# Two instead of three places for split weights from the twelfth unit on, the third becoming two load slots

## What was changed

From the 23rd split slab on (`NARROW_FROM` = 22, after eleven units of two slabs) the splits go around two places. The third place holds its last split slab, number 20 (slab 83), and `RING_OF` then opens it as two load slots after slab 83, where it opened after slab 173 before; the other two places open after slabs 173 and 176 (before: 176 and 170). The splits of unit slabs from there on stand 0.1 us ahead of the moment that their place is freed in the order of steps, instead of 0.1 us behind it; where that moment is the end of a key unit, they come ahead of its `k_take`.

```diff
+NARROW_FROM = 2 * (HEADS + 3)
+PLACE = [i % SPLITS if i < NARROW_FROM else i % 2 for i in range(len(SPLIT_SLABS))]
+IN_PLACE_BEFORE = [max((j for j in range(i) if PLACE[j] == PLACE[i]), default=None) for i in range(len(PLACE))]
+RING_OF = {place: max(w for w, i in SPLIT_NO.items() if PLACE[i] == place) for place in range(SPLITS)}
...
-RING_OF = {SPLIT_NO[ROWS_AT[i]] % SPLITS: ROWS_AT[i] for i in range(XT_SLABS - SPLITS, XT_SLABS)}
...
-        elif kind == "rows" and n >= SPLITS - 1:
-            place = (DONE_US[ROWS_AT[0] - 1 if n < SPLITS else ROWS_AT[n - SPLITS]] + 0.2,) * 2
+        elif kind == "rows" and n >= 2:
+            place = (DONE_US[SPLIT_SLABS[IN_PLACE_BEFORE[i]]] + 0.2,) * 2
         else:
-            freed = DONE_US[SPLIT_SLABS[i - SPLITS]]
-            place = (max(freed, DONE_US[w - SPLIT_LEAD]) + 0.1,) * 2
+            freed = DONE_US[SPLIT_SLABS[IN_PLACE_BEFORE[i]]]
+            place = (max(freed, DONE_US[w - SPLIT_LEAD]) + (-0.1 if kind == "unit" and i >= NARROW_FROM else 0.1),) * 2
...
-                        split = SPLIT_NO[w] % SPLITS
+                        split = PLACE[SPLIT_NO[w]]
...
-                if at >= SPLITS:
-                    sc.wait_ge(slab_used, SPLIT_SLABS[at - SPLITS] + 1)
-                sc.copy(w_hi[:, at % SPLITS, :], slot(("w", w))).then_inc(w_hi_ready, 1)
+                if IN_PLACE_BEFORE[at] is not None:
+                    sc.wait_ge(slab_used, SPLIT_SLABS[IN_PLACE_BEFORE[at]] + 1)
+                sc.copy(w_hi[:, PLACE[at], :], slot(("w", w))).then_inc(w_hi_ready, 1)
...
-                dve.tensor_tensor(w_lo[:, at % SPLITS, :], slot(("w", w)), w_hi[:, at % SPLITS, :].bitcast(F32),
+                dve.tensor_tensor(w_lo[:, PLACE[at], :], slot(("w", w)), w_hi[:, PLACE[at], :].bitcast(F32),
```

## The computation

```python
h = rms_norm(x, norm_g[l])
proj = jnp.einsum('bsd,de->bse', h, w_in[l])                 # 512 x 2048 by 2048 x 10240
q, k, v, g_attn, xr, g_lru, m_attn, m_lru = jnp.split(proj, split_points, axis=-1)
q = rms_norm(q.reshape(B, S, ATTN_HEADS, HEAD_DIM), q_norm_g[l])
k = rms_norm(k.reshape(B, S, ATTN_HEADS, HEAD_DIM), k_norm_g[l])
ya = moba_attention(q, k, v).reshape(B, S, ATTN_WIDTH) * jax.nn.silu(g_attn)
xr = causal_depthwise_conv(xr, conv_w[l], conv_b[l])
yb = rg_lru(xr, lru_wr[l], lru_br[l], lru_wi[l], lru_bi[l], lru_lambda[l]) * jax.nn.silu(g_lru)
ua = jnp.einsum('bse,ed->bsd', ya, w_up_attn[l])
ub = jnp.einsum('bse,ed->bsd', yb, w_up_lru[l])
merged = jax.nn.sigmoid(m_attn) * ua + jax.nn.sigmoid(m_lru) * ub
x = x + jnp.einsum('bsd,de->bse', merged, w_out[l])
pg = jax.nn.sigmoid(jnp.einsum('bsd,de->bse', rms_norm(x, ple_norm_g[l]), w_ple_gate[l]) + b_ple_gate[l])
x = x + jnp.einsum('bsk,kd->bsd', p[l], w_ple[l]) * pg
```

## Baseline

| what | value |
|---|---|
| time, median of 3 runs | 499.41 us (498.38 to 500.0) |
| profiled execution | 500.6 us; span of the slowest core 499.1 us, of all cores 494.1 to 499.1 us |
| TensorE matmul busy | 466.5 us (93%) |
| VectorE, ScalarE, GpSimd busy | 37%, 37%, 9% |
| DMA queue q1 | 146.28 MB, 87.3% of 16 engines' span |
| chain that ended last | PE 84%, DMA 10% (stages<-w_slabs), SyncE's queue 3% |
| granted TensorE clock, by core | 0.991 to 0.999 |

### Profiler output for the unedited kernel

How to read it: one execution, slowest core, us unless ns; L and a number is a source line. 1 busy time by engine, 2 the same in 40 slices (tenths; PEclk the granted TensorE clock), 3 DMA queues, 4 the chain that set the end, 5 groups by cost and what they waited for, 6 DMA issues and landing times.

```text
span 499.1 us, 6521 instructions; the slowest of 8 cores (494.1 to 499.1 us)
## 1 busy us (share of the span) xinstructions
PE 466.5 (93%) x2209; PEld 270.2 (54%) x2209; DVE 186.2 (37%) x214; ACT 182.3 (37%) x232; POOL 46.8 (9%) x65
## 2 busy tenths in 40 slices
PE   1979999999999999999999999999999999999663
PEld 1756656665566556556556556438888733333111
DVE  2757747656573833521441015281110011100101
ACT  4765187665767560150250032353232100012100
POOL 1620133222322120000000000000000000000000
PEclk9989999999999999999999999999999999999999
DMA  7979997796669769978779899999999999999993
GB/s 210 311 227 305 340 319 241 221 323 253 226 249 302 274 220 315 359 242 302 271 223 302 280 319 337 329 336 344 339 326 341 332 343 341 349 345 341 348 314 130
DMA packets 33448, 147.62 MB, mean 296 GB/s; under 512 B 3844, under 2 KB 4996, under 8 KB 25992
## 3 DMA queue, kind: packets, MB, share of 16 engines
q1 hardware_dynamic: 32408, 146.28, 87.3%
q10 hardware_dynamic: 1008, 0.92, 0.7%
HBM read 146.66 MB, written 0.52 MB: 295 GB/s over the span
## 4 chain that ended last, share of the span: by engine, by line
PE 84%; DMA 10%; SPq 3%; DVE 1%; issue 0%; ACT 0%; DVEq 0%; ACTq 0%
PE bank L664 33%; PE bank L654 12%; PE bank L655 11%; PE bank L656 11%; DMA stages<-w_slabs 10%; PE bank L677 3%; PE bank L690 3%; PE bank L678 3%; PE bank L679 3%; SPq L561 3%; PE bank L705 1%; PE bank L772 1%; PE bank L774 1%; PE bank L773 1%; PE bank L793 1%; PE bank L797 1%
## 5 line engine op out<-in xcount | busy, mean ns | idle before, releaser
L654 PE MATMUL bank<-act,w_hl 128*128 128x512 f32 x256 | 105.3, 411 | 14.5 <-DVE act L1013 10.9
L655 PE MATMUL bank<-act,w_hl 128*128 128x512 f32 x256 | 101.6, 397 | 0.0
L656 PE MATMUL bank<-act,w_hl 128*128 128x512 f32 x256 | 101.2, 395 | 0.0
L664 PE MATMUL bank<-stages,x_own 128*64 128x512 f32 x396 | 92.1, 600 | 0.0
L654 PEld LDWEIGHTS bank<-act,w_hl 128*128 128x128 f32 x256 | 49.0, 192 | 45.5 <-issue 36.0
L1006 DVE TENSOR_TENSOR w_hl<-stages,w_hl 128x1024 fp32r<-128x1024 f32 x37 | 46.1, 1253 | 61.7 <-ACT w_hl L836 61.4
L656 PEld LDWEIGHTS bank<-act,w_hl 128*128 128x128 f32 x256 | 49.1, 192 | 10.9
L655 PEld LDWEIGHTS bank<-act,w_hl 128*128 128x128 f32 x256 | 49.3, 192 | 9.6 <-issue 0.2
L836 ACT CAST w_hl<-stages 128x1024 fp32r<-128x1024 f32 x37 | 38.2, 1040 | 39.5 <-DMA stages<-w_slabs 17.0
L664 PEld LDWEIGHTS bank<-stages,x_own 128*64 128x64 f32 x396 | 25.7, 136 | 49.5 <-issue 49.5
L1082 DVE SCALAR_TENSOR_TENSOR xc<-xr_pad,cols,xc 128x512 f32<-128x512 f32 x32 | 27.3, 852 | 3.9 <-DVE xr_pad L1073 1.4
(11 more groups left out here) (205 smaller groups left out, 490.5 us busy)
## 6 DMA issues: line engine op xcount, KB each, us to landing
stages<-w_slabs SPq DMA_DIRECT2D x132, 512.0 KB, 7.1
stages<-w_pairs SPq DMA_DIRECT2D x21, 1024.0 KB, 24.3
late_stages<-w_pairs SPq DMA_DIRECT2D x11, 1024.0 KB, 21.0
lru_stages<-w_pairs SPq DMA_DIRECT2D x7, 1024.0 KB, 20.1
ring_stages<-w_pairs SPq DMA_DIRECT2D x6, 1024.0 KB, 24.2
lru_stages<-w_slabs SPq DMA_DIRECT2D x10, 512.0 KB, 6.7
stages<-xT SPq DMA_DIRECT2D x8, 512.0 KB, 12.2
late_stages<-w_slabs SPq DMA_DIRECT2D x8, 512.0 KB, 9.6
```

The lines of the kernel that those rows point to most:

```text
L654: pe.matmul(dst, hi, act[:, k, 0, :], start=k == 0, stop=False)
L655: pe.matmul(dst, hi, act[:, k, 1, :], start=False, stop=False)
L656: mm = pe.matmul(dst, lo, act[:, k, 0, :], start=False, stop=k == KC - 1)
L664: mm = pe.matmul(dst[a * OWN:(a + 1) * OWN, :], own, slab[:, a * SEQ:(a + 1) * SEQ], start=k == 0, stop=last)
```

## On the chip

The kernel now needs 0.65% more time.

The changed kernel took 502.66 us (502.38 to 503.13), the kernel before in the same rounds 499.52 us. The ratio is 1.0065, with a 95% interval of 1.0048 to 1.0082: 3.2 us slower. The prediction was 497.9 us, with a range that ended at 500.2. In some executions one die runs slower than the other, and ratios and intervals leave these out, while a median in the experiments may include some.

A forecast was written before the change was run, and what follows sets the result against it. Bound by TensorE until about 285 us, while loads wait for slots, then by the saturated DMA. Sum: 499.4 - 3.1 + 1.8 = 498.1 us, put at 497.9 as the stall may be smaller; range 495.7 to 500.2.

The forecast's parts named there:

- the take would come late and TensorE stall: At the scores after the twelfth unit: copy and subtract come before take and square, so TensorE stalls for 1.8 us.
- the DMA is saturated from 285 us to the end: From the opening of the late slots: DMA at full rate, so loads 1.05 MB further ahead land 3.1 us earlier.
- nothing is given back in the rows stage: From the rows stage on: the slot count equals that of before, so the 3.1 us gain stays whole.
- The prediction's own rival: Lead lost in the rows stage or by badly pairing slot order, while the stall remains: 501.2 us; chance of slower 0.13.
- the second stall is free: After the fourteenth unit: the same stall falls into the saturated DMA stretch and costs nothing.
- TensorE would not wait for weights with two places: At the splits: a whole slab of unit work plus two gaps is left, so no wait for weights.
- TensorE runs without a gap until 285 us: Until about 285 us: TensorE is busy throughout and the loads wait for slots, DMA busy 0.80 from 225 to 250 us.

## Review

### Why the prediction was wrong

The main cause of the measured outcome is two stalls of TensorE of 1.5 us each, at the score matmuls after the twelfth and the fourteenth unit, because with two places a split that stands ahead of the key take has to wait for the end of the same unit. Undoing this order alone, with the early slots kept, gave 499.6 us, the time of the kernel before (ratio 0.9996). The two stalls alone, without the early slots, gave 503.1 against 500.3 us, a ratio of 1.0053. And the early slots, which should have paid for the stalls, gave nothing back, as a wait in SyncE's queue used up their lead.

- **That the take would come late and TensorE stall was right.** Forecast were a copy, a subtract, take and square one after the other and a stall of 1.8 us after the twelfth unit. Measured were 1.48 us of waiting, the first load into the late slots went out 1.6 us later, counted from the first scores (81.4 instead of 79.8 us, core 5), and the fourth scores came 3.4 us later for the two stalls together (117.7 instead of 114.4 us from the first scores to the fourth).
- **That the DMA is saturated from 285 us to the end, so that 1.05 MB more of lead take 3.1 us off, was the step that failed.** The lead came: with the early slots and without the stalls the cores had 1.0 MB more 100 us after the first scores. It did not last: 140 us after them they were level with the kernel before. SyncE issues its loads in order, and between two of them stands the load of x1 (the core's own part of x, which takes the place of the keys) with its wait for the fourth scores. From about 309 us (core 5) it issued nothing for 11 us, in both kernels. Before, the transfers in flight lasted just that long. After, with more of them done earlier and the scores later, the DMA stood idle for 2.2 to 5.1 us at a stretch on every core, and the lead was spent there. From the fourth scores to the last landing it took 173.3 us before and 172.9 us after. The kernel before had that wait too, with 10.4 us of it, while its DMA was busy for 0.97 of the time from 300 to 325 us; a busy share says nothing of what a lead will meet. With that load moved to a point where its wait is long over, the lead was still 1.3 MB at 140 us. Then the early slots brought 1.5 us by the times (ratio 0.9977 against 1.0007 for the kernel before with the same move, each to about 0.0015) and 0.8 us by the last landings of the traces.
- **That nothing is given back in the rows stage** was also wrong, though it did not matter in the change itself, as the lead never got that far. With the load of x1 moved, the queue ran out of slots from 385 to 392 us, the DMA share fell to 0.79 and 0.72 in two stretches of 5 us, and of 1.1 MB ahead only 0.3 MB were left. So the equal number of slots gave the lead back there. The prediction's own rival (the lead is lost while the stall stays, 501.2 us) was the case that came, with another place of the loss and a second stall on top.
- **That the second stall is free** does not fit the sum: with both stalls alone the time rose by 2.7 us (interval 2.0 to 3.3), more than one stall of 1.5 to 1.7 us. As the restart of the loads hangs on the fourth scores, what delays TensorE ahead of them delays the last weights; in the traces the last landing follows them at 172.5 to 173.4 us in every kernel. With the early slots and the second stall alone the kernel took 500.3 us, ratio 1.0005, against 0.9996 with the early slots and no stall: about 0.5 us, give or take 1.1. The traces put it at 1.7 us, from an execution that was 0.9 us slower than its kernel's median. So its own share stays open.
- **That TensorE would not wait for weights with two places was right**: no wait for a split at a key unit appears.
- **That TensorE runs without a gap until 285 us** holds from 50 us on; in the first 25 us it was busy for 14.06 us in the kernel before. Nothing in the sum hung on it.

With no gain from the slots, and both stalls at the delay of the fourth scores that was measured afterwards, the sum is 499.5 - 0 + 3.4 = 502.9 us; measured were 502.7.

The Trainium skill, HBM Reference, section Specifications (TRN2), gives an effective share of about 358 GB/s per core with both cores of a pair at work. The trace agrees: all eight cores load at once, and windows of 25 us with a DMA share of 1.00 or more moved 333 to 356 GB/s. The Trainium skill, DMA: Bandwidth & Descriptors, section Anatomy of one DMA — SWDGE (gpsimd) path, says that the DMA engines do not wait on semaphores: a wait is made on the issuing sequencer before it dispatches. The trace agrees: SyncE's queue stood on one wait for 11.3 us in the changed kernel, no load behind it went out, and the DMA ran dry.

### What to carry to other kernels

Before crediting buffers with bytes times bandwidth, follow the issuing queue, not the DMA's share: a wait for something else in the middle of the load order can use up every lead that was built up ahead of it, and transfers in flight that last just as long hide it. Look for the next such point behind it too. Bytes received, counted against the kernel before at a few times, show where a lead is lost; here it went within 40 us. When a ring of buffers gets shorter, a fill may come to wait for the very event that a more urgent step on the same engine waits for; it then has to stand behind that step, unless nothing on the bottleneck engine needs the step soon.

### What the runs showed that was not expected

- A split placed ahead of a key take costs nothing as long as its own wait is already met: with three places and the same order VectorE had done it 7.7 us before the take (229.06 and 236.71 us), and the kernel took 499.3 us, ratio 0.9995.
- The DMA's share did not show the wait of SyncE: 0.97 from 300 to 325 us before, with 11 us without an issue inside it, as the transfers in flight lasted that long.
- A wait of 1.48 us moved the matmuls behind it by some 1.7 us (3.4 us for two, mean of eight cores). Where the remaining 0.2 us each come from was not looked into.
